# Split weights of the projections: the low part moved ahead of the sums out of the banks, the high part ahead of the bank copies

**Profile.** The page is one execution under the profiler, slowest core; times in us unless marked ns, Lnnn a source line. Parts: engine busy times, 40 slices in busy tenths (PEclk is TensorE's granted clock), DMA queues, the critical chain, the costliest instruction groups (busy, mean ns, idle before and its releaser), DMA issues. The chain is left out here.

```text
span 5969.7 us, 101030 instructions
## 1 busy us (share of the span) xinstructions
PE 5503.7 (92%) x31546; PEld 4729.3 (79%) x31547; DVE 3850.1 (64%) x6597; ACT 2872.3 (48%) x4819; POOL 1275.6 (21%) x957
## 2 busy tenths in 40 slices
PE   6799999999899989789999968998999896999997
PEld 5688798898899987678787737978999785888773
DVE  4578887777555558675866456774444555755795
ACT  2334444344377766355656313443666213655671
POOL 2100020000000000054655331100000002644583
PEclk8899999999899999889999989999999897999998
DMA  6846766667799986467978475554353325876987
GB/s 194 228 145 199 185 199 212 182 192 186 212 311 319 316 253 199 153 253 255 345 284 314 169 287 172 179 170 137 121 155 112 127 85 189 312 266 229 346 303 278
DMA packets 888282, 1309.42 MB, mean 219 GB/s; under 512 B 186014, under 2 KB 547149, under 8 KB 887948
## 3 DMA queue, kind: packets, MB, share of 16 engines
q1 hardware_dynamic: 596316, 839.10, 43.5%
q0 software_dynamic: 77168, 294.67, 14.4%
q10 hardware_dynamic: 214464, 171.31, 9.7%
HBM read 974.87 MB, written 348.87 MB: 222 GB/s over the span
## 5 line engine op out<-in xcount | busy, mean ns | idle before, releaser
L493 PE MATMUL qa_ps_out<-qa_x_hi,qa_w_hi 128*128 128x512 f32 x1344 | 539.2, 401 | 61.9 <-DVE qa_w_lo L629 48.9
L493 PE MATMUL qa_ps_out<-qa_x_lo,qa_w_hi 128*128 128x512 f32 x1344 | 532.6, 396 | 0.0
L493 PE MATMUL qa_ps_out<-qa_x_hi,qa_w_lo 128*128 128x512 f32 x1344 | 532.4, 396 | 0.0
L530 ACT ACTIVATE qa_w_hi<-qa_w_whole 128x1024 fp32r<-128x1024 f32 x180 | 191.2, 1062 | 433.3 <-DVE qa_w_whole L620 273.6
L493 PE MATMUL qa_ps_out<-qa_w_hi,qa_x_hi 128*128 128x256 f32 x1344 | 382.3, 284 | 4.1 <-DVE qa_w_lo L629 4.1
L493 PE MATMUL qa_ps_out<-qa_w_lo,qa_x_hi 128*128 128x256 f32 x1344 | 381.1, 284 | 0.0
L493 PE MATMUL qa_ps_out<-qa_w_hi,qa_x_lo 128*128 128x256 f32 x1344 | 381.0, 284 | 0.0
L1969 POOL TENSOR_TENSOR b_ex_w_lo<-b_ex_w_raw,b_ex_w_hi 128x1024 fp32r<-128x1024 f32 x128 | 351.4, 2780 | 127.8 <-ACT b_ex_w_hi L1966 123.7
L1969 POOL TENSOR_TENSOR a_ex_w_lo<-a_ex_w_raw,a_ex_w_hi 128x1024 fp32r<-128x1024 f32 x128 | 349.2, 2760 | 133.5 <-ACT a_ex_w_hi L1966 129.3
L2463 DVE CUSTOM_DVE_ANT_0 ga_minus_s<-ga_ps_s,ga_bias 128x512 f32<-128x512 f32 (+1 forms) x256 | 194.0, 758 | 266.8 <-PE ga_ps_s L2406 253.4
L493 PEld LDWEIGHTS qa_ps_out<-qa_x_hi,qa_w_hi 128*128 128x128 f32 x1344 | 258.3, 192 | 126.5 <-DVE qa_w_lo L629 58.2
(11 more groups left out here) (442 smaller groups left out, 15791.6 us busy)
## 6 DMA issues: line engine op xcount, KB each, us to landing
a_ex_w_raw<-w SPq DMA_DIRECT2D x128, 1024.0 KB, 12.6
b_ex_w_raw<-w SPq DMA_DIRECT2D x128, 1024.0 KB, 12.3
qa_w_raw<-w_qkv_a SPq DMA_DIRECT2D x144, 512.0 KB, 4.8
a_ex_w_raw<-w POOLq DMA_DIRECT2D x66, 1024.0 KB, 9.0
b_ex_w_raw<-w POOLq DMA_DIRECT2D x66, 1024.0 KB, 8.9
da_q_cross<-qT SPq DMA_DIRECT2D x48, 1024.0 KB, 9.9
da_k_parts<-kT SPq DMA_DIRECT2D x48, 1024.0 KB, 11.4
ys<-qa_x_rows POOLq DMA_DIRECT2D x64, 512.0 KB, 4.2
```

Source lines behind the costliest of these rows:

```text
L493: done = pe.matmul(out, stationary, moving, start=(k == 0 and i == 0), stop=(k == KH - 1 and i == 2))
L530: act.activation(w_hi[:, p % W_RING], src, ACT.Copy).then_inc(w_hi_done, 1)
```

**Starting point.**

- median of 3 runs: 5975.75 us (5962.87 to 5979.52)
- profiled execution, its own time: 5971.35 us
- its span: 5969.7 us
- PE busy: 5503.7 us (92%)
- DVE busy: 3850.1 us (64%)
- ACT busy: 2872.3 us (48%)
- POOL busy: 1275.6 us (21%)
- mean granted clock of TensorE: 0.957
- matmuls of `qa` into `ps_out`: 33.4 to 1579.7 us
- matmuls of `qb` into `ps_out`: 3565.7 to 4105.7 us

**Reference program.**

```python
# layer A: D_MODEL 1024, N_DIL 3, 16 heads of 64
qkv = (x @ w_qkv).reshape(B, S, N_DIL, 3, N_HEADS_A, HEAD_DIM)    # 1024 x 9216
...
# layer B
qkv = (x @ w_qkv).reshape(B, rows, GRID_W, 3, H, Dh)              # 1024 x 3072
```

**Patch.** Two calls move within the loop over the products. On ACT, `w_high(p + 3)` now stands before the bank copies and the rounding of x of product p. On VectorE, `w_low(p + 3)` now stands right behind `w_sum(p + 3)`, before the adds out of product p's banks. `finish` and `low_parts` stay where they are, and no instruction is added or taken away.

```diff
@@ scalar: @@
                 for p in range(ALL):
+                    if p + W_RING < ALL:
+                        w_high(p + W_RING)
                     for u in range(2):
                         begin(p, u)
                         for c in tiles_at(2 * p + u):
                             x_high(c)
-                    if p + W_RING < ALL:
-                        w_high(p + W_RING)
                     finish(p)
@@ vector: @@
                 for p in range(ALL):
                     if p + W_RING < ALL:
                         w_sum(p + W_RING)
+                        w_low(p + W_RING)
                     for u in range(2):
                         gather_parts(p, u)
                         for c in tiles_at(2 * p + u):
                             x_low(c)
-                    if p + W_RING < ALL:
-                        w_low(p + W_RING)
                     low_parts(p)
                     mask_bias(p)
```

**After the run.** The edit cost 4.6% of the run time.

The changed kernel takes 6249.48 us (6240.7 to 6263.2) against 5974.76 us, each the median of four executions: the ratio is 1.0463, with a 95% interval of 1.0448 to 1.0479. It is slower by 275 us. The profiled execution of it has a span of 6237.9 us and a mean granted clock of 0.946.

What follows compares the result with a forecast made beforehand. The prediction took TensorE (PE) to bound the stage. Reordered groups losing 76 us and the others 32, less about 15 for waits already present, gave +93 us: 6065 us, slower by 1.5%, range 6000 to 6150.

Steps and rivals of the forecast that it cites:

- VectorE's longer chain: VectorE's work in a query or key block: from 34.4 us to about 43, or 46 with reordering, 5 to 8 above TensorE.
- a wait of about 1.13 us between VectorE's sum and its low part: On VectorE, waiting for ACT's high part of weights: four of a block's seven products gain it; +4.4 us a block in all.
- a lost cover of ACT's high part of the results: Ahead of stage_lo, weights' low part (1.22 us) no longer covers it: 1 us per completing product, +4 per query or key block.
- three slots hide some 12 us in a group of four blocks: Three weight slots were to hide part of the 5 to 8 us per block by which VectorE's chain exceeds TensorE.
- value blocks catch up at no cost: Value blocks, being without stage_lo, were to catch up on the delay of query and key blocks.
- 19 was forecast: Loss of about 19 us in each of the four reordered groups of four blocks, 76 us together.
- 8 were forecast for a group: Loss of about 8 us in each of the four groups without reordering, 32 us together.
- 15 us for waits already present: Waits the kernel already had were to take back about 15 us of the groups' losses.
- The prediction's way to 35 us won: Earlier low parts end TensorE's waits for w_lo, VectorE's new waits fit its idle time: 5940 us; chance of faster 0.12.

**Why the prediction was right in direction and wrong in size.**

The forecast was 6065 us, 90 us slower (its terms add up to 93), within 6000 to 6150 us; the kernel took 6249.48 us, 275 us slower. The direction was right, the time is outside of the range. Two steps failed: the cost at the x tiles was put at nothing, and too much of VectorE's longer chain was taken to be hidden.

**Main cause.** The changed order lets no engine do other work while its partner does the step between two of its own. VectorE stands still while ACT rounds, and in products that turn x tiles both stand still until TensorE ends a product. The cost arises in two separate places. In the 36 products (of 336) during which TensorE also turns x tiles, that is, transposes parts of the input for later products, the order costs about 116 to 121 us: with the order of before put back at these alone the kernel took 6133.75 us, with the new order at these alone 6091.97 us. In the other 300 it costs 157 us, through a longer chain of VectorE. The two make up the measured loss (121 and 157 are 278 us, against 275). With ACT's call alone moved, blocks without tiles were together only some 4 us longer, so the 157 us need VectorE's move; that move by itself was not run. And where VectorE made its sum one product earlier in the changed kernel, 15 of the 18 us came back that the key blocks of the second projection and the first value block behind each pair had lost (one execution): there the loss is VectorE's wait between sum and low part.

**Missed altogether: the x tiles.** The prediction counted adds, sums and low parts and left out that the rounding of x on ACT and its low part on VectorE stand in the same loop, behind the moved calls. After the change the timelines of VectorE, ACT and TensorE show the order of events in the first block of the first pass:

```profile
51.16 1.22 DVE L620 TENSOR_TENSOR qa_w_whole<-qa_w_raw 128x1024 f32<-128x1024 f32 x1
61.15 1.23 DVE L629 TENSOR_TENSOR qa_w_lo<-qa_w_whole,qa_w_hi 128x1024 fp32r<-128x1024 f32 x1 [8.78 <-ACT qa_w_hi L530]
62.29 1.75 DVE L639 TENSOR_TENSOR qa_part<-qa_part 128x512 f32<-128x512 f32 x1
63.97 1.27 DVE L635 TENSOR_TENSOR qa_x_lo<-qa_ps_x,qa_x_hi 128x512 fp32r<-128x512 f32 x2
```

```profile
60.06 1.06 ACT L530 ACTIVATE qa_w_hi<-qa_w_whole 128x1024 fp32r<-128x1024 f32 x1 [9.55 <-PE qa_ps_out L493]
61.03 0.58 ACT L551 ACTIVATE qa_part<-qa_ps_out 128x512 f32<-128x512 f32 x1
61.50 1.07 ACT L538 ACTIVATE qa_x_hi<-qa_ps_x 128x512 fp32r<-128x512 f32 x2
```

```profile
56.26 1.03 PE L460 MATMUL qa_ps_x<-ident,qa_x_rows 128*128 128x128 f32 x8
...
64.80 1.94 PE L460 MATMUL qa_ps_x<-ident,qa_x_rows 128*128 128x128 f32 x8 [4.77 <-DVE qa_x_lo L635]
```

ACT's high part for product p+3 needs the slot of product p, so it waits for the end of that whole product (9.55 us). VectorE, which has made its sum, stands 8.78 us behind it. Only then are the x tiles of the product's first unit rounded and given their low part, and TensorE, which needs one of its two transpose buffers back, waits 4.77 us. This makes a ring through three engines in these products: 116 us over 36 products is 3.2 us each. TensorE's wait for x_lo rose from 5.8 to 57.6 us in the first projection and from 12.2 to 64.0 us in the second; with the order of before at the tiles it was 8.6 and 15.5 us. ACT's move alone costs 74 us, nearly all at the tiles. The Trainium skill, in "TensorE: Matmul & The Clock Gate" (Architectural detail: the array is 16× 32×32, not 1× 128×128), says that the queues of ACT and DVE are strictly first in, first out. The trace agrees: TensorE had turned tiles by 57.29 us, but ACT's rounding of x begins only at 61.50 us, behind the high part of weights that waited and the bank copy.

**Right: both mechanisms on VectorE's chain.** The prediction named a wait of about 1.13 us between VectorE's sum and its low part, and a lost cover of ACT's high part of the results. Both are there. VectorE's waits for w_hi in the first projection rose from 103.9 to 369.0 us, 1.19 us in an ordinary product; those for stage rose from 49.2 to 111.7 us. The first was sized nearly right, the second too large: with the order of before at the tiles, the waits grew by 179 us over 36 blocks and 62 us over 24 query and key blocks, which is 5.0 and 2.6 us a block, where the prediction had added 4.4 and 4. With the cover alone taken away (the low part of results ahead of that of weights) the kernel took 6047.26 us (71 us more). With the sum moved down to the low part it took 6126.12 us (155 us more), but that kernel also delayed ACT's work on the results and lengthened blocks with tiles. The two overlap, so they do not add up to the 157 us; over the whole kernel, how much of it belongs to each was not separated.

**Mis-sized: how much of it is hidden.** A block is seven products; in a reordered one the results are written in class order, and a group is the four query and key blocks of one class in one pass. The prediction set VectorE's chain in a reordered block at 46 us; the blocks take 47 to 52 us. It compared this with an estimate of 38 us for TensorE, and let three slots hide some 12 us in a group of four blocks and value blocks catch up at no cost. In the kernel before, such blocks took 39 to 44 us already, where key blocks without reordering took 38.1: something other than TensorE's work set their pace. With VectorE busy 88 of 100 us there, its chain was probably the longer one and the slots' slack spent; that was not tested by itself. The first block of a group costs nothing (42.7 and 42.5 us), but the debt is paid in the value block behind it (39.0 to 47.1 us). The first group of reordered blocks (blocks 6 to 11 of the first projection) lost 35 us where 19 was forecast, and the four such groups together 130 us where 76 was (with the value blocks behind them, but for the last of each pass; one of these turns tiles). Groups without reordering went as forecast apart from their tiles: the key and value blocks of one lost 8.2 us, where 8 were forecast for a group.

**Not given back.** The prediction took off 15 us for waits already present. In the first projection TensorE's waits for w_lo fell only from 53.0 to 45.8 us, and 97.4 us of waits for its banks came in their place, as VectorE's adds now stand behind the low part. (With only ACT's call moved, no wait for the banks shows.)

**The other side.** The prediction's way to 35 us won, by earlier low parts, did not come about: TensorE's waits for them fell by 7 us only, and the engine that makes them now takes longer for each product.

**What to carry to other kernels.**

When two engines make a chain of steps in turn (sum, round, subtract), put work that is independent between an engine's own two steps; an order that makes each product "earlier" removes exactly that work. Before moving a call that waits ahead of others, list all that stands behind it in the same loop, the rare work too: a wait for the end of a whole product ahead of work that feeds the next one closes a ring. And ask of a buffer's slack whether the kernel before has already spent it: where a block takes longer than TensorE's work alone, it may be gone.

**What was not expected of the hardware.**

ACT's starts of DMAs stand in the chain, before the change and after it. A pair of stores of query or key results took 1.20 us of its queue in the median of the first projection and 1.10 us in the second (1.21 and 1.10 before), about as long as a high part of weights (1.06 us):

```profile
712.02 1.20 ACTq L587 DMA_DIRECT2D qT<-qa_stage  x2
713.34 1.19 ACT L579 ACTIVATE qa_stage<-qa_part 128x512 fp32r<-128x512 f32 x1 [1.35 <-DVE qa_stage_lo L690]
```

The second row names VectorE's low part as the releaser, but in the program ACT waits there only for the low part of the product before, made by 706.6 us; between the two high parts lies the start of the stores. It is most of the 1.41 us that VectorE waits for the second unit's high part. The Trainium skill, in "Perfetto Trace Analysis" (What "DMA-bound" means), puts such slices on the issuing engine's track down to descriptor generation, not to data movement; that ACT does no work of its own meanwhile is what the rows here show.

The clock went with it. The granted clock over the two projections fell from 0.97 and 0.96 to 0.94 and 0.92, between the two levels of 1.2 and 2.4 GHz, and TensorE's busy time in them rose from 1462 to 1526 us and from 508 to 530 us with the same instructions. So TensorE's busy time holds 86 of the 271 us that the projections grew by. The first block of the changed kernel shows both levels: with a wait of 5.31 us ahead and one of 1.50 us within, the granted clock was 0.50 from 47.9 to 55.5 us and a matmul of 512 columns took 0.63 us; by 56.03 us it took 0.39 us. What part of the 86 us lies on the path that sets the end was not separated.
